# Six reorderings in a one-core hybrid attention and MLP layer

## The diff under test

The query-bank copies of projection 2 are all issued before their squares. The two banks of the `tile` ring change places. `gate_fin`, the reciprocal of the branch gates, moves from unit 3 to unit 6, and `fac` of groups 0 and 4 from unit 10 to unit 11 of the group. The last eight sigmoids are split: four where they were, four behind eight more atoms. The forms of pair 14 are made at panel 13 and no longer at panel 12; those of pair 15 no longer at panel 14 but in the first step, and their low parts in the second.

```diff
--- before.py
+++ after.py
@@ -47,7 +47,8 @@
 STEPS = [(half, quad) for half in range(2) for quad in QUADS]
 
 
-FORMS_PLAIN = {3: 8, 5: 9, 6: 10, 8: 11, 9: 12, 11: 13, 12: 14, 14: 15}
+FORMS_PLAIN = {3: 8, 5: 9, 6: 10, 8: 11, 9: 12, 11: 13, 13: 14}
+FORMS_STEP = {0: 15}
 Y_ADDED_AT = {1: [0], 2: [2, 3], 5: [4], 6: [6]}
 
 
@@ -100,6 +101,7 @@
 
 QA_PLACES = 52, 53, 55, 56, 60, 62, 64, 68
 OB_PLACES, OA_PLACES = (70, 80, 81, 82), (85, 95, 96)
+FAC_LATER = 0, 4
 WARM = 8
 
 PLAIN = 2
@@ -201,8 +203,8 @@
 
 
 
-    late = {0: [("qb_hi",)], 1: [("kw_sq",)], 2: [("kw_sum",), ("kc",), ("gate_b",)], 3: [("kc_copy",), ("gate_fin",)], 4: [("kc_sq",)],
-            5: [("kc_sum",)], 6: [("kwT",)], 9: [("kw_copy",)], 11: [("kcT",)]}
+    late = {0: [("qb_hi",)], 1: [("kw_sq",)], 2: [("kw_sum",), ("kc",), ("gate_b",)], 3: [("kc_copy",)], 4: [("kc_sq",)],
+            5: [("kc_sum",)], 6: [("kwT",), ("gate_fin",)], 9: [("kw_copy",)], 11: [("kcT",)]}
     early = {1: [("qb_low",)], 4: [("kw_dup",)], 7: [("kw_low",), ("kc_dup",)], 12: [("kc_low",)]}
 
     def at_unit(u, *what, at=late):
@@ -211,7 +213,7 @@
 
     for ti in range(NU // H):
         at_unit(ti * H + 9, "inv", ti, at=early)
-        at_unit(ti * H + 10, "fac", ti)
+        late.setdefault(ti * H + (11 if ti in FAC_LATER else 10), []).insert(0, ("fac", ti))
     for tt in range(TT):
         s0 = tt * H + CMP_AT
         at_unit(s0, "cmpS", tt)
@@ -290,7 +292,7 @@
             unit_of_step[what] = u
             step(*what)
         if u == SIGMOID_B:
-            step("sigmoid", 1)
+            step("sigmoid", 1, None)
         fill(min(n, 1), now=u)
         if u >= PV_LAG and (u - PV_LAG) % G == G - 1:
             n = (u - PV_LAG) // G
@@ -303,7 +305,7 @@
     step("close", NU // H - 1)
     step("oT_hi", 0, TT - 1)
     step("oT_low", 0, TT - 1)
-    step("sigmoid", 0)
+    step("sigmoid", 0, 0)
     last_mix = late.pop(NU + PV_LAG, [])
     assert not late and not early and not rounds and all(what[0] == "mix" for what in last_mix)
     assert all(qa_done[half, tt] + 2 <= unit_of_step["qa_scale", half, tt] for tt, half in QA_ORDER)
@@ -311,6 +313,8 @@
         step(*what)
     fill(TAIL)
     fill(len(atoms))
+    fill(8, len(atoms))
+    step("sigmoid", 0, 1)
     fill(len(atoms), len(atoms))
     while parts or half_split:
         if half_split:
@@ -355,7 +359,7 @@
 
     for key, b in (("gelT", 4), (("qbT", 2, 0), 7), (("qbT", 2, 1), 6), (("qbT", 3, 0), 4), (("qbT", 3, 1), 5)):
         bank.use(key, b)
-    rings = {"S": (0, 1), "O": (2, 3), "PT": (4, 5), "tile": (6, 7)}
+    rings = {"S": (0, 1), "O": (2, 3), "PT": (4, 5), "tile": (7, 6)}
     turn = dict.fromkeys(rings, 0)
 
     def use_ring(ring, key):
@@ -1193,6 +1197,7 @@
             se.wait_ge(norm_summed, i)
             for tt in range(TT):
                 drain_rows(("proj", C_QB, tt), p_q[:, tt, :], H * DH, tt)
+            for tt in range(TT):
                 wait_drained(se, ("proj", C_QB, tt))
                 nc.scalar.activation(square[:, tt * S:(tt + 1) * S], p_q[:, tt, :], ACT.Square)\
                     .then_inc(norm_squared, 1)
@@ -1292,8 +1297,8 @@
                 elif kind == "kwT":
                     round_keys(("kwT",), kw_hi, R_KW)
                 elif kind == "sigmoid":
-                    m, = a
-                    for i in range(KT):
+                    m, part = a
+                    for i in range(KT) if part is None else range(part * KT // 2, (part + 1) * KT // 2):
                         se.wait_ge(gate_scaled, gate_order(tile_at[("gate", m, i)]) + 1)
                         gi = merge[m][i][:, :]
                         nc.scalar.activation(gi, gi, ACT.Sigmoid).then_inc(sigmoids, 1)
@@ -1465,6 +1470,8 @@
                     take_first(half)
                 if n + 1 < NSTEPS:
                     round_first(n + 1)
+                if m in FORMS_STEP:
+                    round_forms(FORMS_STEP[m])
                 if n + 1 < NSTEPS:
                     round_s12(n + 1)
                     round_s34(n + 1)
@@ -2099,6 +2106,8 @@
             for m, (half, _) in enumerate(STEPS):
                 n = PAIRS + m
                 low_last(n)
+                if m - 1 in FORMS_STEP:
+                    low_forms(FORMS_STEP[m - 1])
                 if m and closes[m - 1]:
                     add_lasts(0)
                 if closes[m]:
@@ -2108,6 +2117,10 @@
                     sum_s34(n + 1)
                 if n + 1 < NSTEPS:
                     low_first(n + 1)
+                if m in FORMS_STEP:
+                    i = FORMS_STEP[m]
+                    scale_pair(i)
+                    sum_forms(i)
                 if closes[m]:
                     add_next(half)
                     if half == 0:
```

## What the kernel has to compute

```python
h = rms_norm(x, g_mix)
q_a, c_a, qi_a, ki_a, wi_a, q_b, kv_b, gate_b, gate_m = split_cols(h @ w_in, COL_SIZES)
o_a = dsa_mixer(...)      # 8 heads over the 128 tokens that an index score picks per query
o_b = nsa_mixer(...)      # 8 heads, three branches: compressed, selected and window keys,
                          # o = g0 * o_cmp + g1 * o_slc + g2 * o_win, g = sigmoid(gate_b)
gate_a_m, gate_b_m = split_cols(gate_m, (D_MODEL, D_MODEL))
merged = sigmoid(gate_a_m) * (o_a @ w_up_a) + sigmoid(gate_b_m) * (o_b @ w_up_b)
x = x + merged @ w_out
h2 = rms_norm(x, g_mlp)
x = x + square(relu(h2 @ w_ff1)) @ w_ff2
```

## Baseline

| what | value |
| --- | --- |
| time, median of 3 runs (lowest, highest) | 742.1 us (741.59, 742.56) |
| profiled execution: its time, its span | 741.73 us, 740.0 us |
| TensorE (PE) busy | 731.7 us, 99% |
| VectorE (DVE), ScalarE (ACT), GpSimd (POOL) busy | 585.3 us, 437.7 us, 177.1 us |
| chain that ended last: PE, DVE, ACT | 83%, 8%, 5% |
| granted TensorE clock, whole span | 1.00 |
| starts of the matmuls with 512 columns around 633 us | 632.84, 633.07, 633.76, 634.07, 634.30 us |
| last eight sigmoids on ScalarE | 4.28 us from 333.13 us |
| a form on VectorE: scale; three sums; three low parts | 1.22; 0.69, 0.43, 0.43; 0.42, 0.69, 1.22 us |
| the eight steps: from one release of the same weight block to the next | 668.87, 678.95 us |

### Its profile

The page is one execution under the profiler, slowest core; times in us unless marked ns, Lnnn a source line. Parts: engine busy times, 40 slices in busy tenths (PEclk is TensorE's granted clock), DMA queues, the critical chain, the costliest instruction groups (busy, mean ns, idle before and its releaser), DMA issues.

```text
span 740.0 us, 12690 instructions
## 1 busy us (share of the span) xinstructions
PE 731.7 (99%) x4686; PEld 651.4 (88%) x4686; DVE 585.3 (79%) x1079; ACT 437.7 (59%) x803; POOL 177.1 (24%) x192
## 2 busy tenths in 40 slices
PE   9999999999999999999999999999999999999998
PEld 9998977877997778777888899999999888799997
DVE  5478889769986877666767988988887788897987
ACT  7768377756767897555356555566556544533341
POOL 3110336523555545300012422222220000000000
PEclk9999999999999999999999999999999999999999
DMA  9621221111111111102533333333332332323332
GB/s 336 252 81 50 76 87 58 57 29 58 53 54 47 49 58 58 57 31 85 199 115 96 105 114 105 96 97 104 114 115 86 100 100 86 108 92 114 115 123 77
DMA packets 22861, 71.00 MB, mean 96 GB/s; under 512 B 2448, under 2 KB 5648, under 8 KB 22544
## 3 DMA queue, kind: packets, MB, share of 16 engines
q1 hardware_dynamic: 22800, 70.19, 30.5%
HBM read 68.08 MB, written 2.10 MB: 95 GB/s over the span
## 4 chain that ended last, share of the span: by engine, by line
PE 83%; DVE 8%; ACT 5%; issue 2%; DMA 1%; POOL 0%; DVEq 0%; SPq 0%; POOLq 0%
PE psum L2143 23%; PE psum L2145 22%; PE psum L2144 22%; PE psum L2151 5%; PE psum L2340 4%; PE psum L2317 2%; PE psum L2318 2%; DVE w_lo L1481 1%; DMA x2T<-in_xT 1%; ACT w_hi L1056 1%; DVE prob L1695 1%; ACT h L1056 1%; ACT q_st L1056 1%; DVE x2T L1848 1%; PE psum L2158 1%
## 5 line engine op out<-in xcount | busy, mean ns | idle before, releaser
L1056 ACT ACTIVATE w_hi<-stage 128x512 fp32r<-128x512 f32 (+4 forms) x149 | 114.7, 777 | 30.6 <-PE psum L2145 26.8
L2143 PE MATMUL psum<-hT_hi,w_hi 128*128 128x256 f32 (+1 forms) x324 | 113.5, 350 | 0.8 <-DVE q_st L1637 0.6
L2144 PE MATMUL psum<-hT_lo,w_hi 128*128 128x256 f32 (+1 forms) x324 | 107.3, 331 | 0.0
L2145 PE MATMUL psum<-hT_hi,w_lo 128*128 128x512 f32 (+1 forms) x264 | 90.6, 343 | 0.0
L1481 DVE TENSOR_TENSOR w_lo<-stage,w_hi 128x1024 fp32r<-128x1024 f32 (+4 forms) x58 | 56.8, 985 | 41.3 <-ACT w_hi L1056 37.1
L1056 ACT ACTIVATE w_hi<-s_sum 128x1024 fp32r<-128x1024 f32 x46 | 48.7, 1060 | 54.3 <-PE psum L2145 52.0
L2144 PE MATMUL psum<-a_lo,w_hi 128*128 128x512 f32 (+1 forms) x224 | 77.0, 344 | 0.0
L1243 ACT ACTIVATE prob<-prob,neg_max 128x128 f32<-128x128 f32 (+3 forms) x96 | 53.8, 560 | 35.4 <-DVE neg_max L1695 34.7
L1020 POOL TENSOR_TENSOR w_lo<-stage,w_hi 128x512 fp32r<-128x512 f32 x46 | 59.6, 1300 | 36.2 <-ACT w_hi L1056 36.0
L2143 PE MATMUL psum<-t_hi,w_hi 128*128 128x256 f32 x240 | 67.9, 283 | 0.0
L2144 PE MATMUL psum<-t_lo,w_hi 128*128 128x256 f32 x240 | 67.9, 283 | 0.0
(11 more groups left out here) (316 smaller groups left out, 2042.4 us busy)
## 6 DMA issues: line engine op xcount, KB each, us to landing
stage<-in_panels SPq DMA_DIRECT2D x104, 512.0 KB, 3.6
xT_in<-in_xT SPq DMA_DIRECT2D x8, 260.0 KB, 5.1
x_in<-in_x SPq DMA_DIRECT2D x4, 512.0 KB, 7.3
phi<-in_phi SPq DMA_DIRECT2D x2, 1024.0 KB, 6.8
x2T<-in_xT SPq DMA_DIRECT2D x1, 2048.0 KB, 9.0
stage<-in_panels SPq DMA_DIRECT2D x8, 212.0 KB, 5.1
stage<-in_panels SPq DMA_DIRECT2D x4, 408.0 KB, 3.1
stage<-in_panels SPq DMA_DIRECT2D x4, 384.0 KB, 5.0
```

The lines of the kernel that those rows point to most:

```text
L1056: return nc.scalar.activation(dst, src, ACT.Copy, scale=scale)
L2143: mm(dst, a_h, b_h, start=start, stop=False)
L2144: mm(dst, a_h, b_l, start=False, stop=False)
L2145: return mm(dst, a_l, b_h, start=False, stop=stop)
```

## Timing with the edit

About level: a run takes 0.38% more time than it did.

The changed kernel took 744.45 us (median of 7 runs, 743.55 to 747.35), the kernel before 741.59 us beside it: a ratio of 1.0038, interval 1.0026 to 1.0050. It is slower by 2.9 us where about 3 us less had been forecast (742.1 to 739.2 us). The profiled execution took 744.45 us over a span of 742.7 us, at a granted clock of 1.00; PE is busy 732.4 us (731.7 us before) with the same 4686 matmuls, so at least 2.0 of the 2.7 us by which the span grew are time in which it stands still.

A forecast was written before the change was run, and what follows sets the result against it. TensorE, busy 731.7 of 740.0 us, was taken as the bound; 4.8 us of stops, less 1 us of new waits and 0.4 us for the forms, left about 3 us: 739.2 us, 8 times in 10 between 737.4 and 741.2 us.

The forecast's parts named there:

- five edits that aim at stops: Whole kernel: five of the six edits were said to aim by name at moments in which TensorE stands still.
- 4.8 us of stops: Whole kernel: the seven stops' estimated worth, against 3.3 us of listed idle time.
- the seven stops: TensorE's idle moments at factors, query bank, query-bank copy, running maximum, 339.43 us and 633.76 us; worth about 4.8 us.
- the two waits for GpSimd's factors: Attention units: TensorE's two waits for the inverse factors, 1.2 us together, listed as idle time to win.
- a 0.42 us stop: At 339.43 us: halving the last sigmoids pulls the next rounding four activations forward and should close this stop.
- One microsecond comes back as new waits: Reciprocal and factors are moved by one to three units, not removed, where VectorE is dense; 1 us expected back.
- The forms in the steps cost 0.4 us: First two steps: 2.8 and 2.3 us more VectorE work just holds the shift; 0.4 us counted for what doesn't.
- the 0.5 us that they win: At 633.76 us: moving one of two neighbouring forms out closes a stop, worth 0.5 us for 0.31 listed.
- VectorE's idle time of 2.21 us: Second step: VectorE was idle for 2.21 us, cited as support that the added form work just holds the shift.
- The prediction's way to the other side: Form work delays sums and rounding; TensorE waits about 2.5 us in each of two steps: 744 us; slower 0.06.
- The query-bank copies win 0.4 us: Query bank: TensorE's 0.4 us wait for the last query-bank copy, which stands behind three squares, can be won.
- a 0.4 us wait: Attention units: TensorE waits 0.4 us for a running maximum while VectorE does the gate reciprocal.

## Looking back

### Why the prediction was wrong

The main cause of the 2.9 us: three of the six edits cost more than all six win. Moving the inverse factors of two groups one unit later is the largest; with that alone put back the kernel took 742.04 us instead of 744.45 us. With all three put back (factors, late sigmoids, forms) it took 739.94 us, 1.9 us under the 741.86 us of the kernel before beside it. That this is only 0.7 us from the forecast of 739.2 us is luck: the forecast counted on the split sigmoids and the moved forms, whose stops this kernel still has, and on the moved factors for the wait of 0.9 us, which the later gate reciprocal ended.

The prediction's sum was loose: it speaks of five edits that aim at stops where its own list gives each of the six one, and 4.8 us of stops less 1 and 0.4 us leaves 3.4 us, not the 2.9 us of the forecast. The steps one by one:

- *Stops of TensorE are where time can be won, and a stop costs more than its listed idle time.* Right. Of the seven stops aimed at six are gone, and the matmuls moved by 0.3 to 1.0 us at each.
- *The later factors win the two waits for GpSimd's factors, 1.2 us.* This step failed, and it is the costliest one. Of those waits one, of 0.3 us near 180 us, belongs to another group and stayed. The other, 0.9 us near 122 us, was ended by the later gate reciprocal: with the factors back at unit 10 it didn't return, and with the reciprocal put back too it did (0.83 us). So the move had nothing left to win. What the move did was to put the factors' transposes directly ahead of another group of matmuls in the same PSUM bank, which then waited for ScalarE's copy of them: idle times of 1.07 and 0.86 us, which cost 1.2 and 1.1 us by the starts of the matmuls.
- *Halving the last sigmoids brings the next rounding forward and closes a 0.42 us stop.* Half right: the stop closed, 0.5 us won. The prediction said nothing of the second half. ScalarE reached those four sigmoids (2.18 us) behind two copies of merged tiles for which it had idled 5.33 and 2.09 us, and two weight roundings had to follow. That opened a stop of 0.66 us and made the load behind the up-projection 0.6 us late; with the sigmoids in one piece the kernel took 743.26 us, 1.2 us less. The Trainium skill (PSUM — Partial Sum Buffer, Engine vs sequencer instructions) states that ScalarE's and VectorE's queues are strict FIFO; this trace agrees: ScalarE stood idle for 5.33 us up to 343.21 us with ready sigmoids behind the copy that it waited for.
- *One microsecond comes back as new waits in the attention units.* Mis-sized: the two waits at the factors alone took 2.3 us. It was a figure that no row stood behind, where the order of units 10 to 12 in the program says which matmuls share the factors' bank.
- *The forms in the steps cost 0.4 us beyond the 0.5 us that they win.* Mis-sized, and the step behind it failed. VectorE's idle time of 2.21 us was counted as if the form's work could fill it. As a sum of VectorE's work that is nearly right: the form's 5.1 us, less 2.4 us of idle time in the two steps before and less the 2.3 us by which the third step's first low part was then ready ahead of its use (673.51 and 675.81 us), leaves 0.4 us, an estimate from these rows.

  But VectorE still idled for 2.07 us, because the work lies in a chain: VectorE's form sums, ScalarE's rounding of them, ScalarE's rounding of the next step's sums, their low part. The chain ended about 1.5 us late and the third step's first low part 0.3 us late; together 1.7 us, and 1.3 us net by the run with the forms put back (743.14 us). With the same work placed behind the sums on both engines the wait for the sums' low part was gone, and TensorE waited 1.9 us at the third step instead, for a low part that began at 677.19 us against 677.12 us: beside the 1.7 to 2.1 us that VectorE idles for ScalarE, two steps haven't the room for 5.1 us more of its work. The prediction's way to the other side had this mechanism, but at 2.5 us in each of two steps it was three times the measured 1.7 us, and in the middle of the kernel it let the stops only come back elsewhere, where the factors lost 2.4 us; that its 744 us lies near the measured 744.45 us is luck.
- *The query-bank copies win 0.4 us.* They did (0.6 us at 74 us), but 0.7 us were lost again by 96.7 us, because VectorE's and GpSimd's chain there kept its times to within 0.1 us (VectorE's copy that the matmuls wait for began at 96.04 us before and at 95.98 us in the changed kernel); the matmuls only met its results earlier. The turned gate banks won 0.7 us. With these two edits alone the kernel took 741.37 us, not measurably less than before: 0.5 us of the win was met again at 415.74 us, where a wait for a low weight part took 0.75 us and no longer 0.27 us.
- *The later gate reciprocal ends a 0.4 us wait.* Mis-sized the good way: where the factors, the sigmoids and the forms were put back, the kernel took 739.94 us with it and 741.37 us without it, 1.4 us. It also ended the wait for the factors, 0.83 us; how, the last section says.

### What to carry to other kernels

Before an operation is moved to end a wait, look at what it will stand ahead of on each engine that it touches: the next user of its PSUM bank, and the next work of the in-order queue that drains it. When several edits aim at one wait, test each alone: here one ended it and another, then useless, cost 2.4 us. Idle time of an engine is room for more work only if the work's results aren't in the chain of what that engine or its partner does next.

### What was not expected of the hardware

The same VectorE instruction took two times. The addition that the gate reciprocal starts with (128x96) took 1.18 us at unit 3 and 0.45 us at unit 6, and the scaling of the window keys (kw_n, 128x512) 1.60 and 1.13 us. In the kernel before, the addition ran from 108.07 to 109.24 us, and GpSimd's timeline there shows

```profile
107.89 1.29 POOL L1020 TENSOR_TENSOR w_lo<-stage,w_hi 128x512 fp32r<-128x512 f32 x1
109.13 1.30 POOL L1027 TENSOR_TENSOR g<-g,rstd_bc 128x512 f32<-128x512 f32 x1
```

The addition ended 0.06 us behind the GpSimd instruction that ran when it started (109.18 us). In the changed kernel the two engines show

```profile
107.29 1.29 POOL L1024 TENSOR_TENSOR w_lo<-stage,w_hi 128x512 fp32r<-128x512 f32 x1
108.54 1.75 POOL L1031 TENSOR_TENSOR g<-g,rstd_bc 128x512 f32<-128x512 f32 x1
```

```profile
108.00 1.13 DVE L1554 TENSOR_TENSOR kw_n<-p_kv,nrstd 128x512 f32<-128x512 f32 x1
```

kw_n started while GpSimd's first instruction ran and ended 0.55 us behind it (108.58 us); GpSimd's next, g, which began before kw_n ended, took 1.75 us instead of 1.30 us. The shorter times fit the same pattern: in the kernel before, kw_n (110.61 us, 1.62 us) ended 0.56 us behind a GpSimd instruction too, and the addition of 0.45 us in the changed kernel (from 112.42 us) ended 0.07 us behind one. So in these rows the length of VectorE's instruction follows how much of GpSimd's was left when it started. The Trainium skill (SBUF — State Buffer, Who interferes with whom) states that VectorE and GpSimd share a pair of ports which the first to issue holds for its whole instruction; these durations agree. That moving the reciprocal shortens VectorE's work by 1.2 us, and doesn't only defer it, was not in the forecast, and it is a gift of the timing: the later places happen to meet less of a GpSimd instruction.

TensorE's clock fell once behind a short stop in the traces kept: with the forms placed behind the sums, after an idle time of 1.87 us, the granted clock was 0.57 from 679 to 683 us, and matmuls of 256 columns started 0.21 us apart for about 3 us, where 0.12 us is usual: most of the stretch at the lower of the clock's two levels, 1.2 and 2.4 GHz. In the profiled execution of the changed kernel the clock stayed at 1.00 over the same stretch, behind an idle time of 1.30 us at 670.80 us.
